# Other start addresses for the weight ring, the high parts of the weights and both halves of the normed input

**Profiler page.** One profiled execution on the slowest core, in us unless ns is written; L12 is line 12 of the kernel. 1 busy time (PEld: TensorE's weight loads), 2 busy tenths in 40 slices (PEclk: granted clock), 3 DMA queues, 4 the chain that ended last, 5 costly groups with the idle time before them and its releaser, 6 DMA issues.

```text
span 1525.8 us, 22008 instructions
## 1 busy us (share of the span) xinstructions
PE 1449.4 (95%) x8752; PEld 1240.3 (81%) x8752; DVE 1117.4 (73%) x1816; ACT 774.8 (51%) x1071; POOL 70.5 (5%) x82
## 2 busy tenths in 40 slices
PE   5899979999999999999999999999999999999998
PEld 5888756899888889777899888856786678799987
DVE  6798867799777757666886566999986765566653
ACT  3765656445433645444655434556556545354442
POOL 0000000000000000000000001830011000000000
PEclk8999999999999999999999999999999999999999
DMA  9866533689677543336566555433334343345551
GB/s 386 330 232 261 221 131 122 230 343 367 244 304 301 188 157 139 138 117 241 180 248 241 175 214 193 149 119 113 136 128 176 111 165 111 110 166 194 194 193 55
DMA packets 42517, 298.56 MB, mean 196 GB/s; under 512 B 4656, under 2 KB 4912, under 8 KB 7472
## 3 DMA queue, kind: packets, MB, share of 16 engines
q1 hardware_dynamic: 39984, 283.52, 50.3%
q0 software_dynamic: 1568, 8.39, 1.5%
q10 hardware_dynamic: 864, 5.24, 1.0%
HBM read 292.94 MB, written 4.19 MB: 195 GB/s over the span
## 4 chain that ended last, share of the span: by engine, by line
PE 47%; DVE 20%; PEld 15%; issue 7%; ACT 6%; DMA 3%; PEldq 1%; POOL 0%; SPq 0%; DVEq 0%; ACTq 0%
PE ps L1063 20%; PE ps L1071 13%; PEld ps L1063 8%; PEld ps L1071 7%; DVE ring_at_lo L1391 6%; ACT w_hi L1377 3%; DMA ring_at<-stream 2%; PE ps L1126 2%; DVE ring_at L1240 2%; PE ps L2702 1%; DVE arena_at L2273 1%; PE ps L3384 1%; DMA mask_bits<-masks 1%; PE ps L1101 1%; DVE arena_at L3269 1%
## 5 line engine op out<-in xcount | busy, mean ns | idle before, releaser
L1391 DVE TENSOR_TENSOR ring_at_lo<-ring_at,w_hi 128x2048 fp32r<-128x2048 f32 x210 | 477.0, 2274 | 167.3 <-ACT w_hi L1377 166.8
L1377 ACT ACTIVATE w_hi<-ring_at 128x2048 fp32r<-128x2048 f32 x210 | 397.5, 1898 | 174.1 <-PE ps L1063 117.0
L1063 PE MATMUL ps<-w_hi,arena_at_lo 128*128 128x512 f32 x1104 | 301.5, 395 | 5.4 <-DVEq L4569 4.7
L1063 PEld LDWEIGHTS ps<-w_hi,arena_at_lo 128*128 128x128 f32 x1104 | 204.6, 188 | 47.8 <-DVEq L4569 5.1
L1071 PE MATMUL ps<-h_hi,w_hi 128*128 128x256 f32 x1344 | 220.4, 286 | 10.4 <-DVE ring_at_lo L1391 6.7
L1071 PE MATMUL ps<-hT_at_lo,w_hi 128*128 128x256 f32 x1344 | 211.4, 279 | 0.0
L1071 PE MATMUL ps<-h_hi,ring_at_lo 128*128 128x256 f32 x1344 | 211.3, 279 | 0.0
L1071 PEld LDWEIGHTS ps<-h_hi,w_hi 128*128 128x128 f32 x1344 | 183.5, 189 | 17.8 <-issue 9.9
L1071 PEld LDWEIGHTS ps<-h_hi,ring_at_lo 128*128 128x128 f32 x1344 | 181.0, 188 | 0.0
L1071 PEld LDWEIGHTS ps<-hT_at_lo,w_hi 128*128 128x128 f32 x1344 | 180.8, 188 | 0.0
L1063 PE MATMUL ps<-ring_at_lo,arena_at_lo 128*128 128x512 f32 x552 | 170.9, 391 | 0.0
(11 more groups left out here) (467 smaller groups left out, 1659.6 us busy)
## 6 DMA issues: line engine op xcount, KB each, us to landing
ring_at<-stream SPq DMA_DIRECT2D x266, 1024.0 KB, 4.9
arena_at_lo<-kept_hi POOLq DMA_DIRECT2D x4, 1024.0 KB, 7.1
arena_at<-bias ACTq DMA_DIRECT2D x4, 768.0 KB, 6.5
kept<-arena_at POOLq DMA_DIRECT2D x4, 512.0 KB, 4.8
arena_at<-kept ACTq DMA_DIRECT2D x2, 1024.0 KB, 5.8
x_res<-x SPq DMA_DIRECT2D x1, 1024.0 KB, 10.4
arena_at<-mem POOLq DMA_DIRECT2D x1, 1024.0 KB, 12.5
kept_hi<-arena_at_lo POOLq DMA_DIRECT2D x1, 1024.0 KB, 6.1
```

The lines of the kernel that those rows point to most:

```text
L1063: mm = pe.matmul(k.ps[:, bank + t, :], x_tile(f, slice(t * P, (t + 1) * P)), w, start=first and n == 0, stop=last and n == 2)
L1377: act.activation(k.w_hi[:, r % HI, 0:n, :], k.ring[:, c % RING, 0:n, :], ACT.Identity).then_inc(k.hi_done, 1)
L1391: dve.tensor_tensor(k.w_lo[:, c % RING, 0:n, :], k.ring[:, c % RING, 0:n, :], k.w_hi[:, r % HI, 0:n, :].bitcast(F32), ALU.subtract).then_i ...
```

**Starting point.**

| | before |
|---|---|
| median of 3 runs | 1537.22 us (1536.38 to 1537.42) |
| profiled execution, span | 1525.8 us |
| TensorE busy | 1449.4 us (95%), 8752 matmuls |
| VectorE busy | 1117.4 us (73%) |
| ScalarE busy | 774.8 us (51%) |
| DMA | 298.56 MB, mean 196 GB/s |
| chain that ended last | PE 47%, DVE 20%, PEld 15%, issue 7%, ACT 6%, DMA 3% |

**Computes.**

```python
for layer in range(DEPTH):
    mod = cond @ ada_w[layer] + ada_b[layer]
    sh1, sc1, g1, sh2, sc2, g2 = jnp.split(mod, 6, axis=-1)
    h = modulate(rmsnorm(x, norm_g[layer, 0]), sh1, sc1)
    mixed = ssd_na_mixer(h, ...) if layer % 2 == 0 else mlstm_mixer(h, ...)
    x = x + g1[:, None, :] * rmsnorm(mixed, norm_g[layer, 1])
    h = modulate(rmsnorm(x, norm_g[layer, 2]), sh2, sc2)
    u = jnp.square(jax.nn.relu(h @ mlp_w1[layer])) @ mlp_w2[layer]
    x = x + g2[:, None, :] * rmsnorm(u, norm_g[layer, 3])
```

**Change tried.** Each place of the ring and of `w_hi` gets 4 more floats, so places step by 8,192 + 16 bytes; a helper cuts the 2,048 floats that are used out of a place. The ring begins at 160 modulo 256 (before: 64), `hT`, and so the low half of the input, at 96 (before: 128). The gap after `w_hi` is such that `h_hi` lies 288 bytes further than before, which is 32 modulo 256. The arena stays at 64. All uses of the two tensors go through the helper; the instructions and their sizes stay.

```diff
+STEP = 4
...
-        self.w_hi = sb("w_hi", [P, HI, CK, CN], F32R)
-        sb("high_gap", [P, 16])
+        self.w_hi = sb("w_hi", [P, HI, CK * CN + STEP], F32R)
+        sb("high_gap", [P, 16 + 56 - HI * STEP])
         self.h_hi = sb("h_hi", [P, KD, TOK], F32R)
...
-        sizes = (("ring", 64, [P, RING, CK, CN]), ("hT", 128, [P, KD, TOK]), ("arena", 64, [P, ARENA]))
+        sizes = (("ring", 160, [P, RING, CK * CN + STEP]), ("hT", 96, [P, KD, TOK]), ("arena", 64, [P, ARENA]))
...
+    def place(self, buffer, n):
+
+        return buffer[:, n, 0:CK * CN].rearrange("p (a b) -> p a b", b=CN)
...
-                w_hi, w_lo = k.w_hi[:, r % HI, kk, :], k.w_lo[:, c % RING, kk, :]
+                w_hi, w_lo = k.place(k.w_hi, r % HI)[:, kk, :], k.place(k.w_lo, c % RING)[:, kk, :]
...
-                sp.dma_start(k.ring[:, slot, :, :], stream[c]).then_inc(k.loaded[slot], 16)
+                sp.dma_start(k.place(k.ring, slot)[:, :, :], stream[c]).then_inc(k.loaded[slot], 16)
```

More of the change, by code:

```diff
@@ L1094, in plain_chunk @@
                 pe.wait_ge(*wait)
-            first, last, w = f == 0, f == self.kt - 1, k.ring[:, c % RING, kk, :]
+            first, last, w = f == 0, f == self.kt - 1, k.place(k.ring, c % RING)[:, kk, :]
             if kind == "tok":
@@ L1162, in narrow @@
             at = slice((f % 4) * P, (f % 4 + 1) * P)
-            w_hi, w_lo = k.w_hi[:, r % HI, f // 4, at], k.w_lo[:, c % RING, f // 4, at]
+            w_hi, w_lo = k.place(k.w_hi, r % HI)[:, f // 4, at], k.place(k.w_lo, c % RING)[:, f // 4, at]
             for n, (x, w) in enumerate([(src.hi_tile(f), w_hi), (src.lo_tile(f), w_hi), (src.hi_tile(f), w_lo)]):
@@ L1177, in plain_narrow @@
                 pe.wait_ge(*wait)
-            mm = pe.matmul(k.ps[:, 4, 0:TOK], k.ring[:, c % RING, f // 4, (f % 4) * P:(f % 4 + 1) * P],
+            mm = pe.matmul(k.ps[:, 4, 0:TOK], k.place(k.ring, c % RING)[:, f // 4, (f % 4) * P:(f % 4 + 1) * P],
                            src.full[:, f, :], start=f == 0, stop=f == KD - 1)
@@ L1238, in guest_dots @@
             dve.wait_ge(k.loaded[c % RING], 16 * (c // RING + 1))
-        w = k.ring[:, c % RING, 2 * (q % 2):2 * (q % 2) + 2, :].rearrange("p a b -> p (a b)")
+        w = k.place(k.ring, c % RING)[:, 2 * (q % 2):2 * (q % 2) + 2, :].rearrange("p a b -> p (a b)")
         dve.tensor_tensor_reduce(w, w, k.cond_row, 1.0, 0.0, ALU.mult, ALU.add, self.guest.column(n, q)) \
@@ L1376, in split_hi @@
         n = 2 if s in k.narrow_splits else CK
-        act.activation(k.w_hi[:, r % HI, 0:n, :], k.ring[:, c % RING, 0:n, :], ACT.Identity).then_inc(k.hi_done, 1)
+        act.activation(k.place(k.w_hi, r % HI)[:, 0:n, :], k.place(k.ring, c % RING)[:, 0:n, :], ACT.Identity).then_inc(k.hi_done, 1)
 def split_lo(k, dve, upto):
@@ L1390, in split_lo @@
         n = 2 if s in k.narrow_splits else CK
-        dve.tensor_tensor(k.w_lo[:, c % RING, 0:n, :], k.ring[:, c % RING, 0:n, :],
-                          k.w_hi[:, r % HI, 0:n, :].bitcast(F32), ALU.subtract).then_inc(k.lo_done, 1)
+        dve.tensor_tensor(k.place(k.w_lo, c % RING)[:, 0:n, :], k.place(k.ring, c % RING)[:, 0:n, :],
+                          k.place(k.w_hi, r % HI)[:, 0:n, :].bitcast(F32), ALU.subtract).then_inc(k.lo_done, 1)
 class Chain(Stage):
```

**After the run.** The edit hardly moved the run time (+0.45%).

The kernel became slower: 1540.00 us median (1539.59 to 1544.42, 9 runs) against 1535.31 us (1528.51 to 1538.50, 9 runs) of the kernel before. The ratio is 1.0045, 95% interval 1.0028 to 1.0062, which is 4.3 to 9.5 us. The profiled executions lie further apart, 1542.6 against 1525.8 us.

What follows compares the result with a forecast made beforehand. TensorE was taken to bound the kernel almost everywhere, busy 1449.4 of 1525.8 us. A 3 to 6 us gain from spread phases, pulled to about 4 us by possible new collisions, gave likeliest 1533 us, range 1521 to 1542.

Steps and rivals of the forecast that it cites:

- Something beside TensorE disturbs its reads: 256-column matmuls of L1071: simultaneous VectorE, ScalarE and DMA accesses guessed to cause about 5% rate difference, about 20 us there.
- Spreading may remove a tenth to a fifth: TensorE matmul reads: spreading address phases removes that part of the disturbance, 3 to 6 us, mean about 4 us gained.
- VectorE, ScalarE and the loads stay: 2048-element work stays at 2289 ns on VectorE, 1911 ns on ScalarE; loads stay near 4.9 us.
- The other side, 1548 us, from places off a 32-byte boundary: Matmuls reading ring places and high parts, or load writes, slightly longer; 1% on those matmuls about 11 us; slower 0.21.

**Why the prediction was wrong.**

The forecast was 1533 us, 4 us to be won. The kernel came out 4.3 to 9.5 us slower. Its 1540.00 us lies inside the stated range, 1521 to 1542 us, but on the side of a loss, which had the smallest chance (0.21).

**The main cause.** It is the phase, the start address modulo 256, of the operand that moves through TensorE against that of the operand loaded beneath it. In the kernel before, the ring (the weights' low parts), the high parts and the arena (here the inputs) all start at 64. In the 1,848 matmuls that move 512 weight columns over inputs loaded from the arena the two then agree, and each takes 227.8 ns on average, 226.7 in steady stretches. The change gives each place of the ring and of the high parts another phase, and TensorE needs 231.7 ns on average: 245 matmuls became 239 in the same 55 us. By the averages this is 3.9 ns x 1848 = 7 us, and the stretches of the three down products, which hold more than half of these matmuls, are 5.7 us longer in the profile. With the 16-byte step alone, and the first places where they had been, these matmuls took 231.4 ns and the kernel 1.0041 of before, about as much as with the whole change (1.0045). With only the starts moved and no step they took 232.1 ns, and the kernel 1.0082: the two in six that move the ring no longer agreed with the arena, and the four that move high parts, which still did, went from 227.9 to 231.3 ns with them. With the high parts stepping by 256 bytes more than before, which keeps every phase, they stayed at 227.8 ns. With all starts equal it made no difference whether they lay at 64 or at 96 (1.0063 and 1.0066 of before, 227.8 and 227.9 ns). So it is the difference of the phases, and not the boundary, that costs.

**The second part: fast stretches that are gone.** The matmuls with 256 moving columns have two steady rhythms before, 113.3 and 117.8 ns, with the same operands. One of them can last for 983 matmuls; what picks it was not tested. In two profiles of the unchanged kernel the long fast stretch lay once from 1350 to 1461 us and once from 757 to 833 us, worth 4.4 and 3.0 us. With the high parts stepping by 256 bytes more than before, and so with the same phases, there was no long one and the form averaged 117.6 ns. After the change it averages between 117.5 and 118.7 ns in stretches of 25 us, 118.0 in all, and no long fast one is left. So this part is 6 us against the first profile of before (116.5 ns) and 1.6 us against the profile that has the phases of before and no long fast stretch. How often the kernel before gets one is not known from so few profiles, so its share in the measured ratio stays open.

**"Something beside TensorE disturbs its reads."** This was the step that failed. The prediction saw 35 or 36 matmuls in 4 us at two times and 37 or 38 at two others and took the difference for collisions with VectorE, ScalarE and DMA, to be thinned by spreading the phases. But the rate holds for tens of microseconds in which VectorE, ScalarE and DMA start and stop: from 1350 to 1461 us every matmul took 113 or 114 ns. The fast rate was seen at 53% DMA share (1400 to 1440 us) and in another execution of the same kernel at 65% (790 to 830 us), and the slow one at the same two shares. From 1400 to 1440 us VectorE was busy for 26.4 us beside the fast rate and 25.5 us beside the slow one. So the neighbours don't set the rate. TensorE has two rhythms here for the same matmuls. Had all of them run at the fast one, that would have been worth (116.5 - 113.3) x 4032 = 13 us, and spreading gave none of it back. What the phases did act on is the moving and the loaded operand of TensorE against each other, 227.8 against 231.7 ns.

**"Spreading may remove a tenth to a fifth."** The spread averaged over phase relations. Before, 1,848 of the 2,904 matmuls that move 512 columns of high or low parts had equal phases, the best relation measured, and averaging took them off it. The 1,056 with the normed input, which had a worse one (233.3 ns), did gain, 1.0 ns x 1056 = 1 us.

**VectorE, ScalarE and the loads stay.** Right: the subtraction on VectorE took 2290 ns (before 2289), the copy on ScalarE 1912 ns (before 1911), a load still 4.9 us.

**The other side, 1548 us, from places off a 32-byte boundary.** The direction was right and the reason was not. With only the starts moved, every place begins on a 32-byte boundary, and the matmuls over arena inputs were as slow as after the whole change (232.1 and 231.7 ns). And with the 16-byte step alone, those that move a place 16 bytes off such a boundary took 231.3 ns and those that move one on it 231.4 ns.

**Half clock.** The profiles overstate the loss. Some 4.9 of their 16.8 us are two stretches at 1.2 GHz which the first profile of before lacks; another execution of the unchanged kernel has them at almost the same places. With the 16-byte step alone there was less such time in the profile than before (23.5 against 28.1 us), and the kernel was slower all the same.

The Trainium skill, in "SBUF — State Buffer", section "Who interferes with whom", gives TensorE two SBUF read ports, one for the moving operand and one for weight loads, and calls them independent. No run here shows the ports, but the traces don't agree that the two reads are without effect on each other: the 512-column matmuls over `h_hi` and `h_lo` went from 233.3 to 228.2 ns when only the starts of these two were moved, from 128 to 64 modulo 256.

**What to carry to other kernels.**

Where a product moves one operand while it loads the other, their start addresses relative to each other are a parameter of the kernel. A step of 16 bytes between buffers gave a good relation up for an average; a step of 256 bytes kept it. The best relation differs between forms (equal for 512 moving columns, not for 256), so read the time from start to start per form before and after such a change, not the engine's busy time. And profile the kernel before more than once: a stretch that looks faster than another of the same form may be luck of the execution.

**What the runs showed of the hardware.**

- Float32r matmuls, 128x128 weights, full clock, moving operand minus loaded weights modulo 256: 512 columns 226.7 ns at 0 and 233.3 ns at 192 (64 over 128); 256 columns 120.0 ns at 0, and 113.3 or 117.8 ns at 64 (128 over 64). 226.7 is twice 113.3. Whether 256 is the period, or a divisor of it does, was tested only in part: 64 is none, since 64 over 64 and 64 over 128 differ.
- A steady rhythm lasted through 983 matmuls (1350 to 1461 us) with identical values in every one of them but for rounding, 113 or 114 ns.
- Two matmuls in six with another phase slowed the other four, 227.9 to 231.3 ns.
- Moving operands that start 16 bytes off a 32-byte boundary were not slower than those on it: 231.3 against 231.4 ns with the 16-byte step alone, 512 columns over arena inputs.
- The time at half clock varied between 23.5 and 42.2 us among the profiles of kernels with the same instructions.
